# A token-major form for the norm ahead of the third FFN

**Profile.** One profiled execution on the slowest core, in us unless ns is written; L12 is line 12 of the kernel. 1 busy time (PEld: TensorE's weight loads), 2 busy tenths in 40 slices (PEclk: granted clock), 3 DMA queues, 4 the chain that ended last, 5 costly groups with the idle time before them and its releaser, 6 DMA issues.

```text
span 2181.1 us, 26021 instructions
## 1 busy us (share of the span) xinstructions
PE 2010.6 (92%) x9702; PEld 1605.2 (74%) x9702; DVE 1145.5 (53%) x2103; ACT 672.2 (31%) x1057; POOL 872.3 (40%) x648
## 2 busy tenths in 40 slices
PE   3989789999899988899999999999999969999997
PEld 3766467788688775557888887788876848888886
DVE  7777874534933667754534534863333454312334
ACT  4232462322122134562221222234434222212211
POOL 4344003444644642105445544543221523444442
PEclk9999899999999998999999999989999979999998
DMA  4222001422532431003324422321120212223221
GB/s 160 75 98 77 25 13 61 155 97 84 215 134 84 157 135 51 15 23 106 120 92 163 154 96 91 121 78 61 60 74 19 98 42 77 91 89 116 96 78 66
DMA packets 32062, 199.15 MB, mean 91 GB/s; under 512 B 3680, under 2 KB 3808, under 8 KB 14048
## 3 DMA queue, kind: packets, MB, share of 16 engines
q1 hardware_dynamic: 27072, 166.74, 22.0%
q10 hardware_dynamic: 4896, 31.15, 4.0%
HBM read 195.78 MB, written 2.10 MB: 91 GB/s over the span
## 4 chain that ended last, share of the span: by engine, by line
PE 49%; DVE 4%; POOL 1%; ACT 1%; issue 1%; DVEq 0%; ACTq 0%
PE psum L1509 42%; PE psum L1531 2%; PE psum L1702 1%; POOL w_lo L565 1%; PE psum L1684 1%; PE psum L1667 1%; PE psum L1960 1%; DVE xT L1017 1%; DVE work L1011 0%; PE psum L1639 0%; ACT w_hi L595 0%; DVE work L1195 0%; PE psum L1630 0%; DVE work L1022 0%; DVE work L1196 0%
## 5 line engine op out<-in xcount | busy, mean ns | idle before, releaser
L565 POOL TENSOR_TENSOR w_lo<-raw,w_hi 128x512 fp32r<-128x512 f32 (+2 forms) x640 | 863.8, 1379 | 1280.2 <-ACT w_hi L595 1280.2
L1509 PE MATMUL psum<-h_hi,w_hi 128*128 128x512 f32 x1560 | 615.5, 395 | 14.0 <-POOL w_lo L565 6.6
L1509 PE MATMUL psum<-h_hi,w_lo 128*128 128x512 f32 x1560 | 612.5, 393 | 0.0
L1509 PE MATMUL psum<-h_lo,w_hi 128*128 128x512 f32 x1560 | 612.0, 392 | 0.0
L595 ACT ACTIVATE w_hi<-raw 128x2048 fp32r<-128x2048 f32 (+2 forms) x176 | 301.4, 1713 | 562.0 <-PE psum L1509 472.1
L1509 PEld LDWEIGHTS psum<-h_hi,w_hi 128*128 128x128 f32 x1560 | 294.6, 189 | 88.0 <-issue 14.6
L1509 PEld LDWEIGHTS psum<-h_hi,w_lo 128*128 128x128 f32 x1560 | 294.4, 189 | 63.9 <-issue 2.4
L1509 PEld LDWEIGHTS psum<-h_lo,w_hi 128*128 128x128 f32 x1560 | 294.6, 189 | 62.3 <-issue 2.3
L1509 PE MATMUL psum<-g_hi,w_hi 128*128 128x512 f32 x528 | 207.5, 393 | 10.4 <-POOL w_lo L565 5.4
L1509 PE MATMUL psum<-g_hi,w_lo 128*128 128x512 f32 x528 | 205.6, 389 | 0.0
L1509 PE MATMUL psum<-g_lo,w_hi 128*128 128x512 f32 x528 | 205.5, 389 | 0.0
(11 more groups left out here) (312 smaller groups left out, 2460.0 us busy)
## 6 DMA issues: line engine op xcount, KB each, us to landing
raw<-w_up SPq DMA_DIRECT2D x66, 1024.0 KB, 4.8
raw<-w_dn SPq DMA_DIRECT2D x48, 704.0 KB, 4.1
mod_w<-w_mod ACTq DMA_DIRECT2D x24, 1024.0 KB, 5.0
raw<-w_c_in SPq DMA_DIRECT2D x13, 1024.0 KB, 4.8
raw<-w_b_in SPq DMA_DIRECT2D x7, 1024.0 KB, 4.8
raw<-w_a_idx SPq DMA_DIRECT2D x5, 1024.0 KB, 5.8
raw<-w_a_out SPq DMA_DIRECT2D x8, 640.0 KB, 3.9
raw<-w_b_out SPq DMA_DIRECT2D x8, 640.0 KB, 3.8
```

Source lines behind the costliest of these rows:

```text
L565: ins = nc.gpsimd.tensor_tensor(LO[slot][:, a:z], RAW[slot][:, a:z], HI[slot][:, a:z].bitcast(F32), ALU.subtract)
L1509: ins = nc.tensor.matmul(out, l, r, start=(k == 0 and m == 0), stop=(k == n - 1 and m == 2))
```

**Timings so far.**

| what | value |
|---|---|
| median of three runs | 2182.49 us |
| the profiled execution's own time | 2182.91 us |
| its span | 2181.1 us |
| PE busy over the span | 2010.6 us (92%) |
| DVE, ACT, POOL busy | 1145.5, 672.2, 872.3 us |
| granted PE clock, 1774.0 to 1779.3 us | 0.50 |
| granted PE clock, 1779 to 1789 us | 0.75 |
| granted PE clock, 1798 to 1804 us | 0.50 |
| square of one chunk on ACT (L658) | 0.63 us |
| root of 128x512 on ACT (L634), in `pre2` | 0.69 us |
| reciprocal of 128x512 on DVE (L995), in `pre2` | 3.35 us |

**Reference program.**

```python
def rmsnorm_2(x, g):
    xf = x.astype(jnp.float32)
    xf = xf * lax.rsqrt(jnp.mean(xf * xf, axis=-1, keepdims=True) + EPS)
    return xf.astype(x.dtype) * g
...
        y = merge_branches(attn, fourier_mix(f), g_a, g_f, w_pa[l], w_pf[l], w_out[l])
        x = x + gt1 * rmsnorm_2(y, g_post1[l])
...
        h2 = modulate(rmsnorm_2(x, g_pre2[l]), sh2, sc2)
        x = x + gt2 * rmsnorm_2(conv_ffn(h2, w_up[l], conv_w[l], conv_b[l], w_down[l]), g_post2[l])
```

**Patch.** For `pre2` alone, the sums are formed with tokens on the partitions, one column in each of banks 0 to 3, with four matmuls for each chunk of squares. The root and the reciprocal work on 128x4. Four matmuls with the identity lay the inverse out over 128x512 in bank 5, from which the scaling reads it. The squares, the scaling and the two parts of h stay as they were.

```diff
--- before.py
+++ after.py
@@ -368,6 +368,7 @@
         ctx_scaled, ctx_hi, ctx_ready = sem("ctx_scaled"), sem("ctx_hi_ready"), sem("ctx_ready")
         final_added, final_summed, final_root = sem("final_added"), sem("final_summed"), sem("final_root")
         final_inverse, final_spread = sem("final_inverse"), sem("final_spread")
+        pre2_inverse, pre2_spread = sem("pre2_inverse"), sem("pre2_spread")
         XR = {"final": 0, "post1": 8, "post2": 16}
 
 
@@ -629,6 +630,8 @@
                     nc.scalar.activation(WARM[:, i:i + 1], cst("eps"), ACT.Sqrt)
                 act.wait_ge(square_used, b + (1 if name in SPREAD + ["mem"] else nch))
                 root, sums = T[:, 2, 0:rows], bank(norm_bank(name), 0, rows)
+                if name == "pre2":
+                    root, sums = ROOT[:], ps[:, 0:4 * S].rearrange("p (t n) -> p t n", n=S)[:, :, 0]
                 if name in SPREAD:
                     root, sums = ROOT[:], ps[:, 4 * S:8 * S].rearrange("p (t n) -> p t n", n=S)[:, :, 0]
                 nc.scalar.activation(root, sums, ACT.Sqrt, bias=cst("eps_squared" if name == "pre1" else "eps"),
@@ -991,6 +994,10 @@
                         nc.vector.reciprocal(INV[:], ROOT[:]).then_inc(inverse_ready, 1)
                         v.wait_ge(inverse_spread, SPREAD.index(name) + 1)
                         inv = bank(4)
+                    elif name == "pre2":
+                        nc.vector.reciprocal(INV[:], ROOT[:]).then_inc(pre2_inverse, 1)
+                        v.wait_ge(pre2_spread, 1)
+                        inv = bank(5)
                     else:
                         step(nc.vector.reciprocal(T[:, 3, 0:rows], T[:, 2, 0:rows]))
                         inv = T[:, 3, 0:rows]
@@ -1606,6 +1613,25 @@
 
             def norm(name, after_sums=None):
                 i, nch, rows, b, s = NORMS[name]
+                if name == "pre2":
+                    for t in range(ROWT):
+                        bank_free(t)
+                    for k in range(nch):
+                        pe.wait_ge(square_ready, b + k + 1)
+                        for t in range(ROWT):
+                            ins = nc.tensor.matmul(bank(t, 0, 1), T[:, k % 2, t * P:(t + 1) * P], ONES[:, 0:1],
+                                                   start=k == 0, stop=k == nch - 1)
+                        ins.then_inc(square_used, 1)
+                    bank_free(5)
+                    pe.wait_ge(pre2_inverse, 1)
+                    for t in range(ROWT):
+                        ins = nc.tensor.matmul(bank(5, t * P, (t + 1) * P), INV[:, t:t + 1].broadcast_to([P, P]),
+                                               cst("ident", P), start=True, stop=True)
+                    ins.then_inc(pre2_spread, 1)
+                    for t in range(ROWT):
+                        last_read[t] = (root_ready, i + 1)
+                    last_read[5] = (scaled_ready, s + nch)
+                    return
                 bank_free(norm_bank(name))
                 if name == "mem":
                     pe.wait_ge(square_ready, b + 1)
```

**Effect.** Change in run time: -0.47%.

The changed kernel takes 2174.09 us (median of 8 runs, 2167.86 to 2176.59) against 2183.74 us before (8 runs, 2180.06 to 2188.30). The ratio is 0.9953, 95% interval 0.9941 to 0.9964, so 7.9 to 12.9 us are gained. The two profiled executions have spans of 2181.1 and 2172.3 us, 8.8 us apart; their own times are 2182.91 and 2174.05 us.

A forecast was written before the change was run, and what follows sets the result against it. TensorE waits around this norm and bounds the stage behind it. The FFN's first matmul moves from 1798.23 to 1785.8, 12.4 us earlier; less 1 us backlog, 11.5 us are gained: 2171.0 us, range 2168.5 to 2174.5.

The forecast's parts named there:

- Where the gain comes from: pre2's sums wait only for bank 4, holding post1's inverse; in banks 0 to 3 they follow the squares through post1.
- an earlier start reaches the end whole: FFN after pre2: bound by TensorE, so its first matmul starting 12.4 us earlier, before the backlog allowance, should carry through whole.
- the slow first matmuls: Start of the FFN behind pre2: its slow first matmuls stay about as they are.
- The backlog of narrow sums: pre2's sums beside post1: 1.4 to 1.8 us a chunk against 1.38 between chunks, backlog up to 3 us, 1 taken.
- Root, reciprocal and laying out: pre2: wide root (0.69 us) and reciprocal (3.35) replaced; last sums' start to first scaling 3.37 us, as in post2.
- Scaling to first matmul: pre2 into the FFN: 2.39 us as in the first FFN's norm, plus about 0.1 for the shift in h_hi.
- The strongest way to no gain: pre2's sums still don't overlap post1 and cost 13.6 us instead of 9.77, eating the roughly 2 us saved: 2184.4 us.

**Why the prediction was right on the gain and wrong on one term.**

The prediction was 2171.0 us, range 2168.5 to 2174.5, 11.5 us gained by its own sum. Measured are 2174.09 us, 0.4 us inside the upper end, 9.65 us less than before by the medians and 8.8 us less between the two profiles. From the last residual chunk to the FFN's first matmul its sum had 7.5 us, the 1 us for a backlog included; measured are 10.27. Of the 2.7 us that it is short, 2.2 are in the backlog, 0.4 in root and laying out and 0.1 behind the scaling. The width of the range covered that, and not the terms.

*Where the gain comes from: right, and shown.* It said that the sums for the third FFN's norm were held back only by bank 4, which keeps the previous norm's inverse until its eighth chunk is scaled, and that other banks let them run beside those residual adds. (As written, the program waits one step longer, for the eighth residual add: the sums started at 1779.34, 0.06 us after it, while the last scaling ended near 1778.56.) With wide sums kept and only their bank changed, the kernel took 2175.43 us, ratio 0.9964 (0.9954 to 0.9974), and the distance from the last residual chunk to the FFN's first matmul fell from 18.95 to 10.95 us; the whole change has 10.27. With the new form kept and its sums held back, the ratio was 0.9996 (0.9982 to 1.0011). The main cause is the bank. On top of it the token-major form gains 3.8 us in root, laying out and scaling and loses 3.1 us in the sums, 0.7 us of distance in all; without the early start it gains nothing.

*That an earlier start reaches the end whole: right.* The FFN's first matmul comes 8.4 us earlier in the record (1789.87 for 1798.23), its first group of 48 matmuls takes another 0.79 us less (13.25 for 14.04), and the span is 8.8 us shorter. The prediction left the slow first matmuls as they were; in the changed kernel they had the half clock for about 4.4 us and before for about 6.1. In all the kernels profiled this group took 12.7 to 14.0 us, so that this part is not to be counted on.

*The backlog of narrow sums: the failed step.* The prediction put 1.4 to 1.8 us on a chunk's sums at half clock against 1.38 us between chunks, but allowed only 1 us for the backlog, "less if the steady work brings the clock back on the way, as it did within the old sums". A chunk took 1.71 us, inside the estimate, but the clock never came back: 64 records in 13.79 us, at 0.50 throughout. The root starts 4.94 us behind the last residual chunk. The prediction's sum had 1.76 us there, 2.76 with the allowance, so 2.2 us are missing. With three quarters of the narrow matmuls of seven chunks left out, the distance to the FFN's first matmul fell by 2.3 us (7.94 for 10.27 us): that is the backlog proper. The other 0.9 us are the last chunk's own sums, 1.88 us at half clock where the last norm had 1.05 at full clock. The mistake was to carry over what the clock did under 128x512 matmuls to 128x1 matmuls. A chunk's sums in the old form also took 1.70 us at half clock; they caught up only because the clock rose to 1.00, where a chunk took 0.86 us. The Trainium skill, in "TensorE: Matmul & The Clock Gate", section "What's actually happening", says that "the default state is throttled, and activity releases the throttle". The old sums, which ran without a gap from 1779.34 and had the clock at 1.00 from 1784, agree; the narrow ones, also without a gap, left it at 0.50, and there the measurement decides.

*Root, reciprocal and laying out: 0.4 us short.* The last norm's rows gave 2.28 us from the root to the first scaling; here it is 2.70, with 2.04 us for the matmuls with the identity where the last norm had 1.71.

*Scaling to first matmul: near, for a reason not seen.* 2.5 us were taken from the first FFN's norm and 2.63 measured. That the old kernel took 4.98 us there was inside the 18.95 us and so in the sum, but was not named as a gain. With the inverse in SBUF (before, and with the bank alone) it is 4.98 and 4.97 us; with the inverse in PSUM it is 2.6 us in all the others. The Trainium skill, in "SBUF — State Buffer", section "Who interferes with whom", says that a VectorE instruction with two SBUF inputs contends with a GpSimd one that reads SBUF, and that one with at most one SBUF input, "outside the 2-port perf modes", does not. The trace agrees: beside GpSimd's split two scalings take 3.16 us from SBUF and 1.40 us with one input from PSUM. The third scaling, with the same two SBUF inputs but with GpSimd done, took 0.75 us, in the kernel before and with the bank alone. So in these traces they are slow only beside GpSimd, though no run moved its work away. The size is not one figure: `h_lo`, whose two inputs lie in SBUF as well, took 1.75 us in the kernel before, and 0.88 and 0.98 us beside the same split in the changed one, against 0.75 with GpSimd done.

*The strongest way to no gain* was that the sums still do not overlap the residual adds and cost 13.6 us where the wide ones cost 9.77. With the sums held back they took 13.81 us, and it came out as said: no gain, 19.2 us from the last residual chunk to the first matmul against 18.95.

**What to carry to other kernels.**

Before a reduction is given a cheaper form, ask what its first matmul waits for: here 8 of 8.7 us hung on a PSUM bank that the stage ahead still read, and changing its number alone brought them. A step that follows a producer chunk by chunk must be faster than the producer at the clock that it will really get. At half clock neither form was: 1.70 us a chunk wide and 1.71 us narrow, against 1.38 us between chunks. The wide sums caught up when the clock rose under them (0.86 us a chunk); under the narrow ones it did not rise. In the last norm, straight behind dense matmuls, a chunk's eight narrow records took 1.05 us at full clock, so a form's cost has to be read at the place where it is put.

**What the runs showed of the hardware.**

- Narrow matmuls (128x1, each with its weight load) without a gap for 13.8 us left the granted clock at 0.50, which is 1.2 GHz. In the kernel before, in the same place and behind a pause of the same length as with the narrow sums held back (11.25 us), 128x512 matmuls without a gap had 0.50 at first and 1.00 from 1784 on, some 4.6 us after their start.
- The clock can fall while TensorE is busy: with narrow sums and wide filler in turn and no gap from 1774 on, it went from 1.00 to 0.53 in the stretch from 1780 to 1782 us. What sets this is not settled by these runs.
- The same eight narrow records took 0.95 us at 1.00 and 1.70 us at 0.50. The two wide records that do the same sum for a chunk took 1.70 us at 0.50 and 0.86 us at 1.00, so at 0.50 the narrow form is no shorter.
- A scaling of 128x512 beside a GpSimd split took 1.58 us with both inputs in SBUF and 0.70 us with one of them in PSUM. With both in SBUF and GpSimd done it took 0.75 us.
